# A hybrid encoder step: heads taken bank by bank, with loads and sample products in another order

### Which function is being tuned?

```python
def fox_prompt(q, k, v, logf):
    ...
        s = jnp.einsum('bqhd,bkhd->bhqk', q[:, q0:q1], k[:, :q1]).astype(jnp.float32) * scale
        s = s + ft[:, :, q0:q1, None] - ft[:, :, None, :q1]
        mask = jnp.arange(q1)[None, :] <= jnp.arange(q0, q1)[:, None]
        p = jax.nn.softmax(jnp.where(mask, s, -jnp.inf), axis=-1)
        outs.append(jnp.einsum('bhqk,bkhd->bqhd', p.astype(v.dtype), v[:, :q1]))
...
    z = jax.nn.sigmoid(ga) * (a_out @ p['w_br_rnn']) + jax.nn.sigmoid(gb) * (att @ p['w_br_att'])
    x = x + (1 + mod[:, 5][:, None, :]) * (z @ p['w_out'])
```

### What was edited?

A head's scores, minimum, exponential, sum and transposes are signalled per bank of 512 keys: two minima and one that combines them, two exponentials with sums of their own, and an addition of the two sums. A bank's scores wait for the exponential of the same bank of the head before. In `MIX` sample products stand earlier against row products and value projections, and row product ("bra", 0) stands after step 15 instead of step 18; it waits for the transposed output of step 10 instead of the last. Cache and weight loads move to later steps. Two modulation tiles are made ahead of the first feed-forward, three fewer during its first two blocks of columns, and GpSimd does one block's low half before a weight split.

```diff
-    v_jobs(1, 0, 1) + [("rs", "gb", 0)] + v_jobs(1, 1, 2) + [("gb", 0), ("prep", 1)] + v_jobs(1, 2, 3) + [("rs", "gb", 1)] +
-    v_jobs(1, 3, 4) + [("gb", 1), ("prep", 2)] + v_jobs(1, 4, 5) + [("rs", "gb", 2)] + v_jobs(1, 5, 6) + [("gb", 2), ("prep", 3)] +
-    v_jobs(1, 6, 7) + [("rs", "gb", 3)] + v_jobs(1, 7, 9) + [("gb", 3), ("rs", "brr", 0), ("step", 0)] +
-    v_jobs(2, 0, 1) + [("brr", 0), ("step", 1), ("rs", "brr", 1)] + v_jobs(2, 1, 2) + [("brr", 1), ("step", 2), ("rs", "brr", 2)] +
-    v_jobs(2, 2, 3) + [("brr", 2), ("step", 3), ("rs", "brr", 3)] + v_jobs(2, 3, 4) + [("brr", 3), ("step", 4)] +
+    v_jobs(1, 0, 1) + [("rs", "gb", 0)] + v_jobs(1, 1, 2) + [("gb", 0), ("rs", "gb", 1), ("prep", 1)] + v_jobs(1, 2, 4) +
+    [("rs", "gb", 2), ("gb", 1), ("prep", 2)] + v_jobs(1, 4, 5) + [("rs", "gb", 3)] + v_jobs(1, 5, 6) + [("gb", 2), ("prep", 3)] +
+    v_jobs(1, 6, 8) + [("rs", "brr", 0)] + v_jobs(1, 8, 9) + [("gb", 3), ("step", 0)] +
+    v_jobs(2, 0, 1) + [("rs", "brr", 1), ("brr", 0), ("step", 1)] + v_jobs(2, 1, 2) + [("rs", "brr", 2), ("brr", 1), ("step", 2)] +
+    v_jobs(2, 2, 3) + [("rs", "brr", 3), ("brr", 2), ("step", 3)] + v_jobs(2, 3, 4) + [("brr", 3), ("step", 4)] +
...
-    [("step", h) for h in range(11, 18)] +
-    [("scores", 0), ("step", 18), ("bra", 0), ("turn", 0), ("bra", 1), ("scores", 1), ("values", 0), ("bra", 2),
+    [("step", h) for h in range(11, 16)] + [("bra", 0)] + [("step", h) for h in range(16, 18)] +
+    [("scores", 0), ("step", 18), ("turn", 0), ("bra", 1), ("scores", 1), ("values", 0), ("bra", 2),
...
-        LOAD_AT[_b] = max(LOAD_AT[_b], MIX_AT["step", 14])
+        LOAD_AT[_b] = max(LOAD_AT[_b], MIX_AT["step", 15])
...
-        LOAD_AT[_b] = max(LOAD_AT[_b], MIX_AT["step", 16])
+        LOAD_AT[_b] = max(LOAD_AT[_b], MIX_AT["step", 17])
...
-        SPLIT_AT[_b] = max(SPLIT_AT[_b], MIX_AT["scores", 0])
+        SPLIT_AT[_b] = max(SPLIT_AT[_b], MIX_AT["turn", 0])
...
+    ADA_EARLY = 2
...
-        h_hi(eng, 0, 2)
         eng.wait_ge(sem("c_loaded"), 16)
         eng.activation(c_rep[:], c_rep[:], ACT.Silu).then_inc(sem("c_act"), 1)
+        h_hi(eng, 0, 2)
...
+        for n in range(ADA_FIRST, ADA_FIRST + ADA_EARLY):
+            ada_tile(eng, n)
...
+            if at == 1:
+                up_gpsimd(eng, n)
             split_w_lo(eng, at + 2)
-            if kind == "A":
+            if kind == "A" and at != 1:
                 up_gpsimd(eng, n)
...
-                up_vector(eng, n, lambda c: ada_tiles(2 if c < 2 else 0))
+                counts = {0: (1, 2, 0), 1: (2, 1, 0)}.get(n, (2, 2, 0))
+                up_vector(eng, n, lambda c: ada_tiles(counts[c]))
...
-        if (kind, n) == ("bra", 0):
-            eng.wait_ge(sem("ring_free"), len(RING_JOBS))
+        if kind == "bra" and n < 2:
+            eng.wait_ge(sem("ring_free"), RING_JOBS["step", 18 if half else 10] + 1)
...
-        else:
-            eng.wait_ge(sem("pa_exp"), h)
         for half in range(2):
+            if h:
+                eng.wait_ge(sem("pa_exp"), 2 * h - 1 + half)
             keys = slice(512 * half, 512 * half + 512)
             eng.matmul(ps[half], q_both[t % 2][:, hh, :], k_hi[n][:, keys], start=True, stop=False)
-            eng.matmul(ps[half], q_pick[t % 2][:, hh, :], k_rest[n][:, keys], start=False, stop=(half == 0))
-        last = eng.matmul(psum[:, OWN0:CTX], ident_r[:], causal_r[:], start=False, stop=True)
-        last.then_inc(sem("pa_s"), 1)
+            last = eng.matmul(ps[half], q_pick[t % 2][:, hh, :], k_rest[n][:, keys], start=False, stop=(half == 0))
+            if half:
+                last = eng.matmul(psum[:, OWN0:CTX], ident_r[:], causal_r[:], start=False, stop=True)
+            last.then_inc(sem("pa_s"), 1)
 
     def head_turn(eng, h):
-        eng.wait_ge(sem("pa_exp"), h + 1)
         for half in range(2):
+            eng.wait_ge(sem("pa_exp"), 2 * h + half + 1)
...
+    def half_min(half):
+        return stat[:, 56 + half:57 + half]
+
+    def half_sum(h, half):
+        return stat[:, 24 + h:25 + h] if half else stat[:, h % 4:h % 4 + 1]
+
     def step_scalar(eng, h):
...
-            eng.wait_ge(sem("pa_mn"), h + 1)
-            if h:
-                eng.wait_ge(sem("pa_t"), 2 * h)
-            eng.activation(pr[:], psum[:, 0:1024], ACT.Exp, bias=stat[:, 8 + h:9 + h], scale=-1.0,
-                           accum_out=stat[:, 24 + h:25 + h]).then_inc(sem("pa_exp"), 1)
+            eng.wait_ge(sem("pa_mn"), 3 * h + 3)
+            for half in range(2):
+                if h:
+                    eng.wait_ge(sem("pa_t"), 2 * h - 1 + half)
+                eng.activation(pr[:, 512 * half:512 * half + 512], ps[half], ACT.Exp, bias=stat[:, 8 + h:9 + h], scale=-1.0,
+                               accum_out=half_sum(h, half)).then_inc(sem("pa_exp"), 1)
...
-            eng.reciprocal(rec, stat[:, 24 + g:25 + g]).then_inc(sem("pa_rec"), 1)
-            eng.wait_ge(sem("pa_rec"), 2 * g + 1)
+            eng.tensor_tensor(rec, half_sum(g, 0), half_sum(g, 1), ALU.add).then_inc(sem("pa_rec"), 1)
+            eng.wait_ge(sem("pa_rec"), 3 * g + 1)
+            eng.reciprocal(rec, rec).then_inc(sem("pa_rec"), 1)
+            eng.wait_ge(sem("pa_rec"), 3 * g + 2)
...
-            eng.wait_ge(sem("pa_s"), h + 1)
-            eng.tensor_reduce(stat[:, 8 + h:9 + h], psum[:, 0:1024], AX.X, ALU.min).then_inc(sem("pa_mn"), 1)
+            for half in range(2):
+                eng.wait_ge(sem("pa_s"), 2 * h + half + 1)
+                eng.tensor_reduce(half_min(half), ps[half], AX.X, ALU.min).then_inc(sem("pa_mn"), 1)
+            eng.wait_ge(sem("pa_mn"), 3 * h + 2)
+            eng.tensor_tensor(stat[:, 8 + h:9 + h], half_min(0), half_min(1), ALU.min).then_inc(sem("pa_mn"), 1)
...
-                if item[1] in (11, 12):
-                    load_cache_k(eng, 0, item[1] - 11)
-                if item[1] in (13, 14):
-                    load_cache_v(eng, 0, item[1] - 13)
+                if item[1] in (11, 13):
+                    load_cache_k(eng, 0, (item[1] - 11) // 2)
+                if item[1] == 16:
+                    load_cache_v(eng, 0, 0)
+                    load_cache_v(eng, 0, 1)
```

More of the change, by code:

```diff
@@ L427, in load_w @@
         elif n > RAW_RING:
-            eng.wait_ge(sem("pa_s"), H)
+            eng.wait_ge(sem("pa_s"), 2 * H)
             eng.wait_ge(sem("key_rest"), H)
@@ L962, in ffn1_vector @@
     def ffn1_vector(eng):
-        ada = [ADA_FIRST]
+        ada = [ADA_FIRST + ADA_EARLY]
         def ada_tiles(count):
@@ L1667, in query_scalar @@
         if t >= 2:
-            eng.wait_ge(sem("pa_s"), 2 * t - 2)
+            eng.wait_ge(sem("pa_s"), 4 * t - 4)
         eng.activation(q_pick[n][:], q_raw[n][:], ACT.Copy).then_inc(sem("q_split"), 1)
@@ L1698, in round_key @@
         if h >= 2:
-            eng.wait_ge(sem("pa_s"), h - 1)
+            eng.wait_ge(sem("pa_s"), 2 * h - 2)
         eng.activation(k_hi[n][:], kf[n][:], ACT.Copy).then_inc(sem("key_hi"), 1)
@@ L1807, in step_vector @@
             eng.wait_ge(sem("pa_pv"), g + 1)
-            eng.reciprocal(rec, stat[:, 24 + g:25 + g]).then_inc(sem("pa_rec"), 1)
-            eng.wait_ge(sem("pa_rec"), 2 * g + 1)
+            eng.tensor_tensor(rec, half_sum(g, 0), half_sum(g, 1), ALU.add).then_inc(sem("pa_rec"), 1)
+            eng.wait_ge(sem("pa_rec"), 3 * g + 1)
+            eng.reciprocal(rec, rec).then_inc(sem("pa_rec"), 1)
+            eng.wait_ge(sem("pa_rec"), 3 * g + 2)
             eng.tensor_scalar(o_tmp[:, g % 2, :], pv_bank[:, 0:HD], rec, None, ALU.mult).then_inc(sem("pa_rec"), 1)
-            eng.wait_ge(sem("pa_rec"), 2 * g + 2)
+            eng.wait_ge(sem("pa_rec"), 3 * g + 3)
             if t >= 2:
@@ L1851, in sample_scores @@
             eng.wait_ge(sem("qd_ready"), 5)
-            eng.wait_ge(sem("pa_exp"), H)
+            eng.wait_ge(sem("pa_exp"), 2 * H)
             eng.wait_ge(sem("pa_pl"), 2 * H)
```

### Where does the old version spend its time?

One profiled execution on the slowest core, in us unless ns is written; L12 is line 12 of the kernel. 1 busy time (PEld: TensorE's weight loads), 2 busy tenths in 40 slices (PEclk: granted clock), 3 DMA queues, 4 the chain that ended last, 5 costly groups with the idle time before them and its releaser, 6 DMA issues. The chain is left out here.

```text
span 1572.8 us, 24298 instructions; the slowest of 8 cores (1545.9 to 1572.8 us)
## 1 busy us (share of the span) xinstructions
PE 1487.1 (95%) x10281; PEld 1382.5 (88%) x10281; DVE 864.4 (55%) x1381; ACT 572.7 (36%) x837; POOL 411.6 (26%) x201
## 2 busy tenths in 40 slices
PE   4889999999999999999999999999998998788997
PEld 2689999999999999999997999999987997566775
DVE  0675655566565655641228763637544754446665
ACT  2631311111121121111127555474654454336554
POOL 0442313323232332223144532324311122000000
PEclk8899999999999999999999888899999998698999
DMA  9641524324142432310100321222476888564672
GB/s 296 222 133 67 150 75 140 96 92 142 61 147 82 133 104 85 108 54 28 54 28 7 105 100 61 84 91 96 147 221 211 226 175 241 196 216 184 250 283 78
DMA packets 64989, 207.06 MB, mean 132 GB/s; under 512 B 5872, under 2 KB 31360, under 8 KB 50160
## 3 DMA queue, kind: packets, MB, share of 16 engines
q1 hardware_dynamic: 62576, 200.72, 40.4%
q10 hardware_dynamic: 2304, 4.79, 0.8%
HBM read 190.43 MB, written 15.05 MB: 131 GB/s over the span
## 5 line engine op out<-in xcount | busy, mean ns | idle before, releaser
L478 PE MATMUL psum<-acts,w_hi 128*128 128x348 f32 (+1 forms) x1440 | 472.3, 328 | 6.6 <-DVE acts L754 2.9
L479 PE MATMUL psum<-acts,w_hi 128*128 128x348 f32 (+1 forms) x1440 | 469.7, 326 | 0.0
L480 PE MATMUL psum<-acts,w_lo 128*128 128x348 f32 (+1 forms) x1440 | 467.6, 325 | 0.0
L453 POOL TENSOR_TENSOR w_lo<-w_raw,w_hi 128x2048 fp32r<-128x2048 f32 x51 | 244.0, 4783 | 394.7 <-ACT w_hi L444 394.7
L444 ACT ACTIVATE w_hi<-w_raw 128x2048 fp32r<-128x2048 f32 x106 | 202.2, 1910 | 262.4 <-PE psum L480 208.9
L478 PEld LDWEIGHTS psum<-acts,w_hi 128*128 128x128 f32 x1440 | 277.5, 193 | 11.0 <-POOL acts L762 4.2
L479 PEld LDWEIGHTS psum<-acts,w_hi 128*128 128x128 f32 x1440 | 277.5, 193 | 1.1
L480 PEld LDWEIGHTS psum<-acts,w_lo 128*128 128x128 f32 x1440 | 277.5, 193 | 0.0
L868 DVE SCALAR_TENSOR_TENSOR x<-psum,mods,x 128x328 f32<-128x328 f32 (+1 forms) x352 | 162.9, 485 | 91.6 <-PE psum L480 91.6
L624 DVE CUSTOM_DVE_ANT_0 ada_junk<-ada_w,c_rep 128x1024 f32<-128x1024 f32 x144 | 207.2, 1439 | 7.7
L478 PE MATMUL psum<-u_hi,w_hi 128*128 128x348 f32 (+1 forms) x528 | 172.8, 327 | 8.3 <-DVE x L868 5.6
(11 more groups left out here) (315 smaller groups left out, 2009.4 us busy)
## 6 DMA issues: line engine op xcount, KB each, us to landing
w_raw<-in_w_blocks SPq DMA_DIRECT2D x106, 1024.0 KB, 6.9
ada_w<-in_w_ada SPq DMA_DIRECT2D x72, 512.0 KB, 4.1
mod_w<-in_w_mod SPq DMA_DIRECT2D x8, 1024.0 KB, 21.4
v_ctx<-v_st SPq DMA_DIRECT2D x32, 256.0 KB, 4.1
kf<-k_ctx SPq DMA_DIRECT2D x32, 256.0 KB, 5.9
vs<-v_ctx SPq DMA_DIRECT2D x16, 512.0 KB, 7.3
k_ctx<-st ACTq DMA_DIRECT2D x8, 512.0 KB, 2.8
kc<-in_cache_k SPq DMA_DIRECT2D x4, 1024.0 KB, 10.8
```

Of the source, the lines that this page charges most:

```text
L453: eng.tensor_tensor(w_lo[m][:], w_raw[n][:], w_hi[m][:].bitcast(F32), ALU.subtract).then_inc(sem(f"w_lo_{name}"), 1)
L478: eng.matmul(out, w[0], act[0], start=first, stop=False)
L479: eng.matmul(out, w[0], act[1], start=False, stop=False)
L480: return eng.matmul(out, w[1], act[0], start=False, stop=last)
```

### How fast was the old version?

| | |
|---|---|
| median of 3 runs | 1573.33 us (1558.7 to 1582.86) |
| profiled execution: its time, span of the slowest core | 1574.58 us, 1572.8 us |
| spans of the 8 cores | 1545.9 to 1572.8 us |
| TensorE products, weight loads | 1487.1 us (95%), 1382.5 us (88%) |
| VectorE, ScalarE, GpSimd | 864.4 us (55%), 572.7 us (36%), 411.6 us (26%) |
| DMA | 207.06 MB, mean 132 GB/s |

### What did the forecast say?

The prediction took TensorE to set the pace, losing time in the first and last attention steps. Gains of 4, 6, 3 and 2 us, with about zero for the tiles, made 15 us: 1573 to 1558 us, between 1537 and 1575.

### What happened to the run time?

Faster: a run takes 1.3% less time than it did.

The changed kernel took 1551.19 us (median of 11 runs, 1540.28 to 1692.72) against 1573.33 us (11 runs) before: a ratio of 0.9873, 95% interval 0.9826 to 0.9919, or 20 us less. The profiled execution took 1557.01 us, with spans of 1531.3 to 1555.2 us. The mean span fell by 18.3 us, from 1552.0 us (6 executions) to 1533.7 us (5).

The account below looks back on a forecast made before the run.

Parts of the forecast that it names:

- Two modulation tiles brought forward to the start: Start of the kernel, ahead of the first feed-forward: making two modulation tiles earlier was put at about zero.
- The first steps: First attention steps, 1195 to 1222 us: earlier sample products let weights be split earlier, taking back 4 of 6.1 us idle.
- Bank by bank: Last five attention steps or so: minimum and exponential per bank shorten a head's exposed chain, net 0.4 us a step, 2 us.
- The row block in the last steps: Last attention steps: the first row block fills idle time and loses the 4.8 us wait for att, 6 us.
- The late loads: Attention steps: cache and weight loads leave the steps where they delayed the values, saving 3 of 8.8 us.

### Why the time was in the range and the reasons mostly not

**The main cause is in the first feed-forward, which was priced at zero.** The kernel became 20 us faster (0.9873), within a range of 1537 to 1575 us forecast around 1558, and the mean span of its eight cores fell by 18.3 us. With the early modulation tiles and GpSimd's order put back, and all of the attention's change kept, the ratio was 0.9943 and the mean span 11.1 us longer. The last gate product started at 805.6 us before, at 805.7 us in that run, and at 794.3 us with the change, as means of eight cores.

Before, VectorE made four modulation tiles of two reductions each beside each of the first two gate blocks. The first reduction of each block ran into GpSimd's weight split and took 4.9 us instead of 1.2. So VectorE's residual update came late: TensorE waited 5.6 us for it and 2.7 us for GpSimd, and ran behind the waits at a granted clock of 0.66 to 0.84, between its two levels of 1.2 and 2.4 GHz. The change makes two tiles ahead of the blocks, two fewer beside them, and lets GpSimd do the second block's low half before the split; the second block's reductions then no longer meet the split, and one wait of 0.6 us is left. From the first to the last gate product the change saves 14.9 us (721.1 to 706.2), for 7.7 us of waits. With GpSimd's order alone put back, a reduction of 4.88 us, a wait of 4.3 us and 5.3 us of time returned.

"Two modulation tiles brought forward to the start: about zero" missed both sides. It counted the work moved and not the wait that it ended; and the early tiles aren't free, as one of their reductions runs into a weight split (5.39 us) and the first gate product starts 3.6 us later. The prediction took only the attention's lines from the list of TensorE's waits, where the 5.6 us stood fifth, ahead of the 4.8 us for att that it did use. It didn't mention GpSimd's order.

**The first steps: 4 us forecast, 1.4 delivered.** Moving the sample products ahead was right in kind and in size. From the exponential of step 0 to that of step 8 it was 82.2 us before, and 78.2 us with the new order and whole heads: 4.0 us, with a wait of 3.3 us for the weight split gone. With the heads by banks it is 80.8 us, so 2.6 us were given back by the other part of the change. Some 1.5 of them are two waits for VectorE that grew, for an attention output and for a sum in the sample branch, and 1.0 is busy time of TensorE.

**Bank by bank: 2 us of gain forecast, a loss of about 3 measured.** With whole heads and the rest of the change, the kernel took 1538.93 us, a ratio of 0.981 (0.9727 to 0.9892), and its mean span was 3.0 us less than with banks. The forecast weighed the shorter chain against one tiny minimum and one more fixed cost, in the last steps alone. It left out that all steps pay, 2.6 us up to step 8, and it left out the addition of the two sums. That addition reads two operands in SBUF and lasted 0.16 us in most steps, but 1.21 to 2.28 us in two or three late ones on each core, where GpSimd was subtracting for the keys: it ended when GpSimd did. VectorE's reciprocal, minimum and the rest stood behind it, and TensorE waited for them (7.7 us for the low half of the probabilities as a mean of the cores, 3.4 with whole heads). With the two sums in adjacent columns a reduction in its place took 0.16 us at most, and the stretch from step 11's exponential to the first transpose of z, the sum of the two gated branches, went from 69.7 to 65.5 us. The Trainium skill, SBUF — State Buffer, section Who interferes with whom, says that a VectorE instruction with two SBUF inputs contends with a GpSimd instruction that reads SBUF, and that one with a single SBUF input, outside the two-port modes, does not; the traces agree, with 2.24 us against 0.15. That the kernel as a whole gains by the reduction isn't shown: its mean span was 1533.4 us against 1533.7, two executions against five.

**The row block in the last steps: 6 us forecast, some 3 at most.** With it back behind the last step, the distance from the last exponential to the first transpose of z was 42.6 us against 42.4, so that stretch shows nothing; the mean span was 3.2 us longer, three executions against five. The 4.8 us wait for the last pair's output, att, is gone, but 3.6 of them are gone without the move too. In the kernel before, VectorE took a weight split of 2.29 us ahead of that output, and the change does the split elsewhere. The rest, 1.2 us, was traded for a wait of 2.2 to 2.4 us for the samples' exponential, which the block had covered.

**The late loads: 3 us forecast, about 3 found, for another reason.** The waits for the values' load (8.8 us on one core, 6.3 as a mean) are gone, but the moved loads neither were needed for it nor did it alone: with the loads put back the waits stayed at 0 on every core, and with whole heads, or with the reduction, 3.2 and 2.3 us of them returned though the loads stayed moved. So the longer steps by banks seem to cover that load. With the late loads put back the mean span was 3.3 us longer, two executions against five, and TensorE waited 2.1 us longer for the low half of the probabilities. Why is open.

Together: the feed-forward gave 11.1 us, and all of the attention's change 7.2 us (1552.0 to 1544.8 with the feed-forward put back), half of the 15 us that were forecast for it. The parts, read one at a time, add up to about that: 4.0 for the sample products, 3.2 for the row block, 3.3 for the late loads, less 3.0 for the banks; the middle two rest on few executions. That the forecast sum came near was luck: the missed gain of the feed-forward stood in for what the attention didn't give.

### What carries over to other kernels?

Price every line of the list of waits that a diff touches, the small ones in dense stages too: a wait of TensorE in a stage that is otherwise full costs its length and the slower clock behind it. Where VectorE is late, look for single instructions far above their usual time, and at what GpSimd does then. When work is split in two, count the instruction that joins the halves, and look at what it reads and what GpSimd reads at that time; where it matters, lay the halves side by side, so that a reduction of one operand is enough. A sum that comes out right is no proof of its terms: put back one part at a time.

### What did the runs show of the hardware?

Two kinds of VectorE instruction with two operands in SBUF, a small and a large one, waited for a GpSimd instruction that was under way. An addition of one number per partition took up to 2.28 us instead of 0.16 beside a subtraction of 64 x 1024 elements (2.36 us), and ended with it. A reduction of 128 x 1024 elements took 4.86 us instead of 1.23 beside a weight split (4.58 us), and ended 1.08 us behind it. Two waits of 2.7 and 5.6 us in a stage where TensorE is busy from end to end were followed by a granted clock of 0.66; with 7.7 us of them gone the stage took 14.9 us less. On some cores, in some executions of either kernel, the granted clock was 0.84 to 0.85 from 830 to 1010 us with TensorE 98 to 99% busy, and the way from the feed-forward's end to the first exponential took 395 to 399 us instead of some 380. The Trainium skill, TensorE: Matmul & The Clock Gate, Part 1, tells of a peak-current limiter that takes a whole die to 13/16 of the clock, 81.2%; the stretch of 0.81 between 900 and 1020 us on core 5 of the kernel before agrees with that figure, but not with the whole die: in that execution cores 4 and 5 ran from 830 to 1010 us at 0.85, cores 6 and 7 of the same die at 1.00.
